# A decoder layer's value projection, made by the product form of the queries and keys instead of by plain panels

## What was changed

Three things change.

- Values are made by four more units (8 to 11) after the eight of queries and keys; the eight `v` panels go. The unit's two tiles lie in `scaled`, are turned inside the following unit (the last pair behind the first `u` panel) and copied to `v_nat`. The last product's output moves from VectorE to ScalarE.
- The mixing moves into units 5 to 8, two tiles in each, behind the third and the sixth product. The rows are scaled by ScalarE (`nat_scale`) before, and the gain `norm_c` is applied with the bias after the mixing, in place of `nat_norm` on VectorE. Several tiles get new places in memory, and the samples' new values come in four parts.
- In the first up unit, the copy of the second product stands ahead of the rounding of two weights.

```diff
-PAIRS = (("qk", KT), ("up", FT))
+PAIRS = (("qkv", 3 * KT // 2), ("up", FT))
+V_UNIT = KT
+MIX_UNIT = 5
...
# ScalarE, the units
+                    if i == 3:
+                        act.wait_ge(g_rs, 1)
+                        for j in range(3):
+                            nat_scale(j)
+                    if i == 4:
+                        nat_scale(3)
+                        nat_scale(4).then_inc(g_norm, 1)
-                    for j in (4, 5, 6):
+                    for j in (4, 5):
                         hi_of(j, i + 1, t)
+                act.wait_ge(pair_mm, NJ * i + 7)
+                act.wait_ge(pair_out, 4 * i + 3)
+                dst, a = qkv_tiles(i)
+                nc.scalar.activation(dst[:, a + 1, 0:HT], pair_bank(6, i, s), ACT.Copy,
+                                     scale=-(DK ** -0.5) if i < KT // 2 else 1.0).then_inc(pair_out, 1)
...
# ScalarE, ahead of the first up unit
             act.wait_ge(mm_done, FIRST["down"])
+            product_copy(1, QK, 1)
             for j in (5, 6):
                 hi_of(j, QK, 1)
...
# VectorE
+            def v_copy(n, u):
+                dve.wait_ge(turned, 2 * KT + n + 1)
+                nc.vector.tensor_copy(v_nat[:, :, n * P:(n + 1) * P], bank(4 + u).rearrange("p (j d) -> p j d", j=QT))
+                nc.vector.tensor_copy(v_samp[0:NS, n * P:(n + 1) * P], bank(6 + u)[0:NS, 0:P]).then_inc(nat_done, 1)
...
+                if i > V_UNIT:
+                    if i == V_UNIT + 1:
+                        dve.wait_ge(early_stored, 48)
+                    for u in range(2):
+                        v_copy(2 * (i - V_UNIT - 1) + u, u)
                 dve.wait_ge(pair_mm, NJ * i + 4)
                 dve.wait_ge(pair_copied, 3 * i + 3)
-                nc.vector.scalar_tensor_tensor(dst[:, a, HT:T], pair_bank(3, i, s), scale, square[:, 0:HT],
+                nc.vector.scalar_tensor_tensor(dst[:, a, HT:T], pair_bank(3, i, s), scale, rms_b[:, 0:HT],
                                                ALU.mult, ALU.add).then_inc(pair_out, 1)
+                if mixes is not None:
+                    mix_bias(mixes, 0)
...
-                dve.wait_ge(pair_mm, NJ * i + 7)
-                nc.vector.tensor_scalar(dst[:, a + 1, 0:HT], pair_bank(6, i, s), scale, None, ALU.mult).then_inc(pair_out, 1)
+                if mixes is not None:
+                    mix_bias(mixes + 1, 1)
...
-                if 3 <= i < 3 + QT:
-                    nat_norm(i - 3)
...
-            for n in range(KT):
-                split_lo(FIRST["v"] + n + 2, n % 2)
-                mix_bias(n, n % 2)
-                nat_copy(v_nat, n, n % 2, 2 * KT, QT + 1)
...
# TensorE
+            for i in range(QK):
+                for j in range(NJ):
+                    if i == 0 and j == 1:
+                        pe.wait_ge(acc_free[1], FIRST["u"] // 2)
+                    product(j, i, 1 - i % 2)
+                    if i == 0 and j == 2:
+                        turn_tile("s", KT - 1, 1, KT)
+                    if j in (2, 5) and MIX_UNIT <= i < MIX_UNIT + KT // 2:
+                        mix(2 * (i - MIX_UNIT) + j // 3, j // 3)
+                    if j in (1, 2) and i > V_UNIT:
+                        if i == V_UNIT + 1 and j == 1:
+                            pe.wait_ge(g_bias, KT)
+                        v_turn(2 * (i - V_UNIT - 1) + j - 1, j - 1)
-            for n in range(KT):
-                u = n % 2
-                if n < 2:
-                    pe.wait_ge(pair_out, 4 * QK - 1 + n)
-                slot_free("v", n // 2, u)
-                panel(FIRST["v"] + n, u, h_hi, h_lo)
-                if n:
-                    pe.wait_ge(g_bias, n)
-                    turn_tile("v", n - 1, 1 - u, 2 * KT)
-                wait(pe, nat_done, 2 * KT + n - 1)
-                mix(n, u)
...
             slot_free("u", 0, 0)
+            pe.wait_ge(pair_out, 4 * QK - 1)
             panel(FIRST["u"], 0, h_hi, h_lo)
-            pe.wait_ge(g_bias, KT)
-            turn_tile("v", KT - 1, 1, 2 * KT)
+            for u in range(2):
+                v_turn(KT - 2 + u, u)
+            pe.wait_ge(pair_out, 4 * QK)
...
# SyncE, the loads around the first u panels
-            stream(FIRST["v"], FIRST["v"] + 4)
+            stream(FIRST["u"], FIRST["u"] + 2)
             sp.wait_ge(pages_loaded, 16)
             sp.wait_ge(pair_mm, NJ * QK)
             key_pages(0)
-            stream(FIRST["v"] + 4, FIRST["u"] + 2)
+            stream(FIRST["u"] + 2, FIRST["u"] + 4)
             sp.wait_ge(bias_skewed, 48)
+            sp.wait_ge(vs_stored, 16)
```

More of the change, by code:

```diff
@@ L73 @@
 QK = FIRST_PAIR["up"]
-STREAM_AT = {"qk": FIRST["v"], "up": FIRST["down"], "down": FIRST["down"] + 2 * QK + 2 * FT}
+STREAM_AT = {"qk": FIRST["u"], "up": FIRST["down"], "down": FIRST["down"] + 2 * QK + 2 * FT}
 NJ = 7
@@ L166, in decoder_layer @@
         TILES = [P, KT, T]
-        q_at, merged_at, v_at, mix_at, o_at, z_hi_at = 0, 18432, 36864, 57344, 75776, 94208
+        q_at, merged_at, v_at, mix_at, o_at, z_hi_at = 0, 18432, 36864, 53248, 75776, 94208
+        sm_at, wq_at = 71680, 92160
         assert r_at + o_at + 2 * 18432 <= tail_at
@@ L173, in decoder_layer @@
         m_g, rms_m = at(merged_at, ("m_g", [P, KT, MEM]), ("rms_m", [P, MEM]))
[L174 to L178, removed]
+        b_sel, rel_line = at(sm_at, ("b_sel", [BUCKETS + 1, REV]), ("rel_line", [HEADS, REV]))
+        kmT_new, vm_new = at(v_at, ("kmT_new", [P, KT, MEM]), ("vm_new", [P, MT, D]))
+        warm, = at(v_at + 8192, ("warm", [P, P]))
+        s_nat, = at(sm_at, ("s_nat", [P, KT, QT + 1, P]))
         nat_square, = at(merged_at, ("nat_square", [P, QT, D]))
-        sg = Region(r_at + o_at + 20480)
+        sg = Region(r_at + v_at)
         norm_b = sg.take("norm_b", [P, D])
@@ L184, in decoder_layer @@
         nat_square_s = sg.take("nat_square_s", [P, D])
-        assert sg.at <= tail_at
-        w_hi_q, w_lo_q, w_raw_q = at(v_at, ("w_hi_q", [P, 3, KW], F32R), ("w_lo_q", [P, 3, KW], F32R),
+        assert sg.at <= r_at + mix_at
+        w_hi_q, w_lo_q, w_raw_q = at(wq_at, ("w_hi_q", [P, 3, KW], F32R), ("w_lo_q", [P, 3, KW], F32R),
                                      ("w_raw_q", [P, 2, D]))
-        w_sum_q, = at(v_at + 4 * 3 * KW, ("w_sum_q", [P, 3, KW]))
+        w_sum_q, = at(wq_at + 4 * 3 * KW, ("w_sum_q", [P, 3, KW]))
         ht_hi = Region(x_at).take("ht_hi", [P, KH, 4, HT], F32R)
@@ L191, in decoder_layer @@
         ht_raw, = at(mix_at, ("ht_raw", [P, KH, 4, HT]))
-        sg_ws = Region(diag_at).take("sg_ws", [NS, GROUPS, NS])
-        qT, kT, v_nat, mixT = at(0, ("qT", TILES), ("kT", TILES), ("v_nat", [P, QT + 1, D]), ("mixT", TILES))
-        o_sg = at(o_at, ("o_sg_hi", TILES, F32R), ("o_sg_lo", TILES, F32R))
+        sgd = Region(diag_at)
+        sg_ws = sgd.take("sg_ws", [NS, GROUPS, NS])
+        norm_c = sgd.take("norm_c", [P, KT])
+        assert sgd.at <= x_at
+        qT, kT, v_nat = at(0, ("qT", TILES), ("kT", TILES), ("v_nat", [P, QT, D]))
+        v_samp = Region(tail_at).take("v_samp", [P, D])
+        mixT, = at(sm_at, ("mixT", [P, KT, (QT + 1) * P]))
+        o_sg = (at(wq_at, ("o_sg_hi", TILES, F32R))[0], at(sm_at, ("o_sg_lo", [P, KT, (QT + 1) * P], F32R))[0])
         logit_p, aT_p, p_junk, a_p = at(mix_at, ("logit_p", [P, 2, 2, SEQ]), ("aT_p", [P, 2, SEQ]),
@@ L207, in decoder_layer @@
         assert ks.at <= h_at
-        k_odd, = at(mix_at, ("k_odd", [P, HEADS, KEYS]))
+        k_odd, v_new0 = at(mix_at, ("k_odd", [P, HEADS, KEYS]), ("v_new0", [P, 2 * DV]))
+        v_new1, v_new2 = at(wq_at + 18432, ("v_new1", [P, 2 * DV]), ("v_new2", [P, 2 * DV]))
         k_slot = (k_even, k_odd)
@@ L218, in decoder_layer @@
         s_junk = da.take("s_junk", [64, DV])
+        v_new = (v_new1, v_new2, v_new0, da.take("v_new3", [P, 2 * DV]))
         assert da.at <= tail_at + 5 * 4 * T
@@ L307, in pair_s, with qkv_tiles @@
             return w_sum[:, j - 3, :] if j >= 3 else (w_sum_q if early_unit(i) else w_sum_b)[:, j, :]
+        def qkv_tiles(i):
+            return ((qT, 2 * i), (kT, 2 * i - KT), (scaled, 0))[2 * i // KT]
         def pair_part(j, i, s):
@@ L585, in value_pages, with new_values @@
                         .then_inc(v_loaded, 16)
-                sp.dma_start(v_new[0:TS, :], vs_out[b * TS:(b + 1) * TS, :]).then_inc(v_new_loaded, 16)
+                for g in range(2 if b == 0 else 4):
+                    new_values(b, g)
+            def new_values(b, g):
+                sp.dma_start(v_new[g][0:TS, :], vs_out[b * TS:(b + 1) * TS, 2 * DV * g:2 * DV * (g + 1)])\
+                    .then_inc(v_new_loaded, 16)
             def load_x(c, loaded):
@@ L624, in _ @@
                                           ap=[[REV, HEADS], [-1, P], [1, SEQ]])).then_inc(bias_skewed, 16)
-            stream(FIRST["s"] + 6, FIRST["v"], 0)
-            sp.wait_ge(w_lo_done, FIRST["v"])
+            stream(FIRST["s"] + 6, FIRST["u"], 0)
+            sp.wait_ge(w_lo_done, FIRST["u"])
             load_pair(1, 0, STREAM_AT["qk"])
```

(137 more changed lines are left out.)

25 lines of the change are left out of this document (14 added, 11 removed).

## The program it belongs to

```python
h = _rmsnorm(x, g_attn)
z = h @ w_in
zq, zk, zv, zu, zs, zm, zg = jnp.split(z, offs, axis=-1)     # 1024 wide each, zg 3072
o_da = differential_attention(zq, zk, zv, ...)               # causal for the prompt, paged cache for samples
vn = _rmsnorm(gelu(zs), sg_norm)                             # per row, over 1024
mix = jnp.einsum('gts,bnsgd->bntgd', tril(sg_w), vn) + sg_b  # within chunks of 128 (8 for samples)
o_sg = gelu(zu) * mix
o_mx = cross_attention(zm, mem_k, mem_v)
merged = sum of gates[r] * (branch_r @ w_branch[r])
x = x + merged @ w_out
a, b = jnp.split(_rmsnorm(x, g_ffn) @ w_up, 2, axis=-1)
x = x + (silu(a) * b) @ w_down
```

## The kernel as it stood

| | before |
|---|---|
| median of 3 runs | 1318.64 us (1318.54 to 1318.88) |
| the profiled execution's own time | 1319.94 us |
| its span in the profile | 1318.0 us |
| TensorE matmul (PE) busy | 1297.0 us, 98% |
| VectorE (DVE) busy | 723.3 us, 55% |
| ScalarE (ACT) busy | 545.3 us, 41% |
| GpSimd (POOL) busy | 113.1 us, 9% |
| granted TensorE clock, share of full speed | 0.998 |

### One profiled run, no edit

The page is one execution under the profiler, slowest core; times in us unless marked ns, Lnnn a source line. Parts: engine busy times, 40 slices in busy tenths (PEclk is TensorE's granted clock), DMA queues, the critical chain, the costliest instruction groups (busy, mean ns, idle before and its releaser), DMA issues.

```text
span 1318.0 us, 25717 instructions
## 1 busy us (share of the span) xinstructions
PE 1297.0 (98%) x9986; PEld 1227.4 (93%) x9986; DVE 723.3 (55%) x1279; ACT 545.3 (41%) x1062; POOL 113.1 (9%) x149
## 2 busy tenths in 40 slices
PE   9999999999999999999999999999999999999997
PEld 8899999999888888988988989999999999999997
DVE  6756784334666422222344233578888888863333
ACT  5544642123577622212322343255555555552220
POOL 4465000000000101000000000010000000000001
PEclk9999999999999999999999999999999999999999
DMA  8454225343212287867598112341222222122221
GB/s 291 145 181 166 89 73 173 116 135 106 73 68 91 108 266 260 255 202 249 201 331 292 48 64 76 108 146 64 97 96 95 95 95 95 61 83 96 81 95 72
DMA packets 82091, 179.15 MB, mean 136 GB/s; under 512 B 5869, under 2 KB 40941, under 8 KB 80982
## 3 DMA queue, kind: packets, MB, share of 16 engines
q1 hardware_dynamic: 77750, 158.31, 35.2%
q10 hardware_dynamic: 2496, 12.58, 2.7%
q0 software_dynamic: 1760, 7.08, 1.6%
HBM read 166.13 MB, written 14.18 MB: 137 GB/s over the span
## 4 chain that ended last, share of the span: by engine, by line
PE 64%; issue 31%; DVE 2%; POOL 1%; DMA 1%; ACT 1%; POOLq 0%; SPq 0%; ACTq 0%; DVEq 0%
PE acc L2043 43%; PE acc L2220 7%; PE ps L2300 2%; PE ps L2281 2%; PE ps L2357 1%; PE ps L2334 1%; PE ps L2465 1%; PE ps L2481 1%; PE ps L2291 1%; POOL ssum L1892 1%; PE ps L2432 1%; PE ps L2070 1%; DVE w_lo L1268 1%; PE ps L2242 1%; PE ps L2414 1%
## 5 line engine op out<-in xcount | busy, mean ns | idle before, releaser
L1268 DVE TENSOR_TENSOR w_lo<-w_raw,w_hi 128x1024 fp32r<-128x1024 f32 x120 | 150.7, 1256 | 284.2 <-ACT w_hi L757 284.1
L2043 PE MATMUL acc<-h_hi,w_hi 128*128 128x288 f32 x896 | 207.4, 313 | 1.9 <-DVE h_lo L1352 1.9
L2043 PE MATMUL acc<-h_lo,w_hi 128*128 128x288 f32 x896 | 192.5, 296 | 0.0
L2043 PE MATMUL acc<-h_hi,w_lo 128*128 128x288 f32 x896 | 192.3, 296 | 0.0
L757 ACT ACTIVATE w_hi<-w_raw 128x1024 fp32r<-128x1024 f32 x120 | 126.8, 1056 | 156.3 <-PE acc L2547 74.2
L2043 PEld LDWEIGHTS acc<-h_hi,w_hi 128*128 128x128 f32 x896 | 142.2, 189 | 12.7 <-issue 8.9
L2043 PEld LDWEIGHTS acc<-h_hi,w_lo 128*128 128x128 f32 x896 | 143.7, 188 | 0.0
L2043 PEld LDWEIGHTS acc<-h_lo,w_hi 128*128 128x128 f32 x896 | 143.7, 188 | 0.0
L2220 PE MATMUL acc<-xs_hi,w_hi 128*128 128x288 f32 x352 | 104.2, 296 | 1.6 <-DVE w_lo L1433 1.5
L2220 PE MATMUL acc<-xs_lo,w_hi 128*128 128x288 f32 x352 | 104.5, 297 | 0.0
L2220 PE MATMUL acc<-xs_hi,w_lo 128*128 128x288 f32 x352 | 104.5, 297 | 0.0
(11 more groups left out here) (394 smaller groups left out, 2916.3 us busy)
## 6 DMA issues: line engine op xcount, KB each, us to landing
w_raw<-w_stream SPq DMA_DIRECT2D x150, 512.0 KB, 3.7
v_pg<-cache_v SPq DMA_DIRECT2D x32, 512.0 KB, 5.2
w_raw_b<-w_stream SPq DMA_DIRECT2D x22, 512.0 KB, 4.2
w_raw_q<-w_stream SPq DMA_DIRECT2D x16, 512.0 KB, 4.5
k_even<-cache_k SPq DMA_DIRECT2D x16, 512.0 KB, 7.2
k_odd<-cache_k SPq DMA_DIRECT2D x16, 512.0 KB, 6.6
km_pg<-mem_k ACTq DMA_DIRECT2D x6, 1024.0 KB, 6.9
vm_pg<-mem_v ACTq DMA_DIRECT2D x6, 1024.0 KB, 7.1
```

The lines of the kernel that those rows point to most:

```text
L1268: nc.vector.tensor_tensor(w_lo[:, u, :], raw(p, u), w_hi[:, u, :].bitcast(F32), ALU.subtract)\
L2043: last = nc.tensor.matmul(acc[a][:, c, 0:n], w[:, u, k * P:(k + 1) * P], x[:, k0 + k, c * n:(c + 1) * n], start=start and k == 0 and t == ...
```

## On the chip

Change in run time: +0.50%.

The changed kernel takes 1325.87 us (median of 4 runs, 1324.77 to 1328.04) against 1318.64 us, a ratio of 1.0050 (95% interval 1.0036 to 1.0064): about 7 us slower, where 5.4 us faster was forecast. The traces, one execution each, differ by 5.4 us (1323.4 against 1318.0 us).

The account below looks back on a forecast made before the run. The matrix engine was taken to bound the kernel, by its matmul count and breaks in their row. 1318.64 - 7.4 (fewer matmuls) + 2.1 (extra breaks) - 0.1 (moved copy) = 1313.2 us, between 1311.3 and 1315.8.

Parts of the forecast that it names:

- Fewer matmuls, 52.0 us to 44.6 us: Value stage: eight panels of 52.0 us replaced by four product-form units of 44.6 us, 7.4 us less.
- 2.1 us given back: Value stage: turns and mixings stand apart, some sixteen breaks instead of eight, at 0.13 us each.
- eight breaks of 0.13 us: Value panels before: each return from turning and mixing to the panel costs about 0.13 us.
- VectorE just in time: Last three value units: despite added copies, VectorE gets the first two outputs out before the seventh product.
- the slower case: VectorE delays three value units 1.4 us each, third panel waits some 4 us: 1321.5 us; chance of slower 0.03.
- The copy of the second product, moved ahead in the first up unit, worth 0.1 us: First up unit: copy comes 1.5 us sooner, but the pause moves behind the next product; 0.1 us gained.
- The third u panel waiting some 4 us: Third panel after the value units: waits some 4 us for weights queued behind key pages; slower side only.

## Looking back

### Why the prediction was wrong

**The main cause.** The kernel was forecast 5.4 us faster and came out 7 us slower. The change made the value stage 6.56 us shorter and gave back more than that in two other places, because it moved loads to worse places in the order in which SyncE issues them. The larger: half of the first sample's new values was asked for behind four key pages of 512 KB, TensorE stood 5.99 us and then ran at half clock, and 8.4 us were lost. With these two 8 KB loads ahead of the pages, and nothing else altered, the kernel went from 1.0050 to 0.9991 of the time before (7.8 us). The smaller: weights of the third u panel behind the values stood behind the first sample's key pages, 3.8 us; and the fifth panel's stood behind them and behind bias tables that wait for a store, which shows once the third's are moved ahead. With all three orders of loads altered and the rest of the change as it was, the kernel took 1313.80 us against 1319.19 us before, a ratio of 0.9955 (0.9938 to 0.9972). The trace of the kernel after adds up: 1.4 us ahead when the units begin, 6.6 us gained by them, 3.8 and 8.4 us lost in the two places, 0.9 us lost at the end of the kernel to a fall of the clock, and its first store of the output comes 5.3 us later than before.

- **Fewer matmuls, 52.0 us to 44.6 us, with 2.1 us given back because sixteen turns and mixings now stand apart instead of in eight pairs: right in kind, the 2.1 us too large.** Two mixings add 2.91 us to a unit and two turns 1.11 us; for four such pairs of each that is 16.1 us. Before, a tile took 8.39 us, of which its 48 matmuls at 0.133 us are 6.37 us, so a turn and a mixing with their breaks took 2.02 us, 16.2 us for eight. Standing apart they cost nothing more. So the gain was 8 x 6.37 - 44.6 = 6.4 us, and where the weights of the third and fourth u panel were put ahead of the key pages the lead over the kernel before (how much sooner the same event comes) grew by 6.56 to 6.58 us from the first unit to the second u panel behind the units. The 52.0 us already held eight breaks of 0.13 us, 1.0 us in all, and only those were to be given back; I charged sixteen.
- **VectorE just in time with its copies in the value units: right.** A value unit takes 12.25 us against 11.14 us of a bare one. The two turns alone make up the difference: each takes 0.46 us until the next product starts (238.50 to 238.96), and that product's first step is 0.09 us longer than the others. In the trace of the kernel after, TensorE has no pause of even 0.02 us in the value units. So the 1.4 us a unit that the slower case charged to VectorE did not come (its sum, 1313.2 + 4.2 + 4, makes 1321.4, not 1321.5).
- **The copy of the second product, moved ahead in the first up unit, worth 0.1 us: right within 0.1 us for the kernel after, where it was worth nothing.** From one request for weights to the next over the start of the up projection it is 17.50 and then 12.26 us before, 17.52 and 12.27 us after. The copy of the second product came sooner, and the pause went from the fourth product to the fifth, which waits for the copy of the third, at 920.26 in after. In three later traces with the same copy the clock fell at this place (next section but one), and 1.1 us were lost; whether the copy has a part in that was not tried.

```profile
916.24 0.40 ACT L909 ACTIVATE cp<-acc 128x288 f32<-128x288 f32 x1
...
919.72 0.63 ACT L895 ACTIVATE w_hi_b<-w_sum_b 128x512 fp32r<-128x512 f32 x1 [1.52 <-DVE w_sum_b L1457]
920.26 0.39 ACT L909 ACTIVATE square<-acc 128x288 f32<-128x288 f32 x1
```

- **The third u panel waiting some 4 us for weights behind the key pages: named, priced, and left out of the sum.** It stood only in the sentence on the slower side. It happened: a start 2.2 us late and 1.6 us more at half clock, 3.8 us. The diff showed the new order plainly; it belonged in the likeliest case. Without it the forecast would still have missed: with only the new values' two loads put ahead, the ratio was 0.9991, not faster.
- **The samples' new values in four parts: not looked at.** This is the step that failed, with the third panel's wait beside it. The prediction put this part of the change at nothing: it took the memory layout as a matter of places only. But new places brought a new time at which the loads may go out, and with it a new place in the queue, 190 us behind the stage that was being counted. Its 8.4 us alone turn a forecast of 1313.2 us into 1321.6 us, slower than the 1318.64 us before.

The Trainium skill, page "DMA: Bandwidth & Descriptors", section "Queues, rings and completion order", says that each transfer engine takes the descriptors of a ring in the ring's order. That agrees with two loads of 8 KB that kept TensorE waiting for 5.99 us when they were asked for behind 2 MB of pages, and not at all when they were asked for ahead of them. It is not the whole of it: behind the pages the two loads were also issued 10 us later (463.97 against 453.92), since SyncE issued the pages first, from 457.30 on, in 6.63 us; no run tells the two apart.

### What to carry to other kernels

A change that moves buffers also moves loads: list every load whose order or earliest time changes, even far from the stage that is being made faster, and ask of each what large transfers stand ahead of it in its queue and who waits for it. Small loads that something waits for go ahead of prefetches; weights of the next panel go ahead of data that is needed much later (here key pages asked for at 275.01 and first read by TensorE at 449.39). And put into the sum any wait that the diff shows and that you can price, rather than only into the risk.

### What the runs showed of the hardware

The clock fell after short pauses that I had not counted as a danger, and not every time. In the first up unit TensorE pauses and does ten matmuls of one column in every trace. In the trace of before the pause is 1.51 us and ends 1.7 us ahead of these matmuls; in the five traces of kernels with the second product's copy moved ahead it is 1.17 us and stands behind them. In three of these five the clock then fell, in two it did not, nor in the one trace of before. Windows of the run with both the new values' loads and the third and fourth u panel's weights put ahead of the key pages (window, its length, busy us and count for PE, PEld, DVE, ACT and POOL, then granted clock, share of the DMA engines, GB/s):

```profile
908.40:911.40 3.00, 1.83 (x17) 1.77 (x16) 2.87 (x7) 1.46 (x3) 0.00 (x0) 1.00 0.53 162
911.40:914.40 3.00, 3.00 (x15) 3.00 (x15) 1.70 (x8) 0.00 (x0) 1.19 (x1) 0.53 0.46 187
```

TensorE worked 1.83 us in 3 us, then ran mostly at half clock for 3 us. The lead over the kernel before falls by 1.1 us there, in all three traces in which the clock fell.

A second place shows plainly that the same pause can go either way. Behind the u panels TensorE stands 1.44 or 1.45 us in each of the five traces of the changed kernel. The clock fell behind it only in the run with the third and fourth panel's weights alone put ahead. Its windows first, then those of the run with the new values' loads put ahead as well:

```profile
333.00:336.00 3.00, 1.55 (x12) 1.29 (x10) 2.04 (x7) 1.80 (x6) 0.00 (x0) 1.00 0.00 0
336.00:339.00 3.00, 2.86 (x10) 1.32 (x9) 2.17 (x8) 1.09 (x4) 0.00 (x0) 0.63 0.01 3
```

```profile
333.00:336.00 3.00, 1.56 (x12) 1.33 (x12) 1.83 (x5) 2.01 (x6) 0.00 (x0) 1.00 0.00 0
336.00:339.00 3.00, 2.85 (x20) 1.86 (x18) 2.74 (x12) 1.09 (x4) 0.00 (x0) 1.00 0.01 3
```

The end of the kernel shows a fall behind matmuls of one column too: sixteen matmuls that only keep the engine busy took 2.38 us in the trace of before and 3.74 us in after, and all five traces of the changed kernel lose about 0.9 us there. Timeline of PE, before and then after:

```profile
1304.41 2.38 PE L2132 MATMUL ps<-g_hi_late,w_hi 128*128 128x288 f32 x16
```

```profile
1308.85 3.74 PE L2180 MATMUL ps<-g_hi_late,w_hi 128*128 128x288 f32 x16
```

Why it falls in one execution and not in the next was not tried. The Trainium skill, page "TensorE: Matmul & The Clock Gate", section "HAM oscillation — how this bites in real kernels", tells of waits for data after which the matmuls start throttled. The 5.99 us wait agrees (granted clock 0.50 behind it); that a pause of 1.17 or 1.45 us can do it, and need not, was new to me.
